# Order of the expert-weight loads, and the place of the last extra-block step, in a fused decoder-layer kernel on one core

## The chip, the core and the metric

The kernel runs on one core of one Trainium2 chip. The metric is the device time of one execution in microseconds; three runs of the kernel before gave 829.72, 830.15 and 831.86 us, so its median is 830.15 us. Lower is better.

## What is computed

One decoder layer for 512 prompt tokens and 64 sample tokens (576 in all), float32. A mixer (convolution and sparse attention) comes first; the change touches only what follows it, a mixture of 32 experts with two experts for each token:

```python
eid = g_star[:, None] * EXP_PER_GROUP + top_i
comb = jnp.sum(jax.nn.one_hot(eid, N_EXPERTS) * w_tok[..., None], axis=1)
hid = jax.nn.silu(jnp.einsum('nd,edf->nef', xf, w_gate)) * jnp.einsum('nd,edf->nef', xf, w_up)
y = jnp.einsum('nef,efd->nd', hid * comb[..., None], w_down)
```

`w_gate`, `w_up` and `w_down` of one expert are 1024 x 128 floats each, 512 KB, so an expert is three loads and 1.57 MB, and all of them 50.3 MB.

## The kernel before

The code orders each engine's instructions by hand and joins them by semaphores. After the mixer the router runs (logits on PE, choices on DVE), and the 1152 (token, expert) pairs are sorted into blocks of 64 rows. Block numbers 0 to 31 are the first blocks of the experts; numbers from 32 on ("over" blocks) hold the rows of experts that have more than 64. One step handles two blocks, `x = 2p` and `x = 2p + 1`, so 18 usual steps (`NUSUAL`) handle blocks 0 to 35. Which pair of blocks a step handles stands in `STEPS` (L136): steps 0 to 6 take pairs 0 to 6, step 7 takes pair 16 (blocks 32 and 33), steps 8, 9, 10 take pairs 7, 8, 9, step 11 takes pair 17 (blocks 34 and 35), and steps 12 to 17 take pairs 10 to 15. The numbers here count steps from 0; counted from 1, the extra-block steps are the 8th and the 12th.

On PE a step is: `turn` (L2524, transposes of the gathered rows), `gates_ups` (L2534, 32 matmuls), `hidden` (L2540) and `downs` (L2550). `gates_ups(p)` comes ahead of `downs(p - 1)`. A turn waits for its gathered rows, `gates_ups` for the gate and up weights of both blocks, `downs` for their down weights. `busy` (L2479) fills PE's idle time with transposes that nobody reads. GpSimd (POOL) gathers the rows of a step four steps ahead (`rows_in`, L1064) and scatters each step's results (`rows_out`, L1069), both by indirect DMA.

Weights live in 11 homes, places in SBUF for one expert each (`home_w`, L427). Blocks 0 to 10 use homes 0 to 10, the later ones `block % 11`, and over block n uses home `n`; `in_home(x)` lists the earlier uses of the home of `x`. The first 11 experts are loaded while other work runs. The other loads are asked for by SP in one list, at the end of its program: `next_gate_up(x)` (L796) reads an expert number from SBUF, waits until `gates_ups` of the last user of the home is done, and issues two loads; `next_down(x)` does the same behind `downs` of that user, with one load. SP issues in order, so an ask that waits holds all that stand behind it. An over block may be empty or may find its expert's weights still in its home; then the ask issues nothing and only counts the semaphore up, but it still waits for the home first.

The list of before goes through x = 11, 12, 13, ..., 35, each `next_gate_up(x)` followed by `next_down(x - 2)`. In it x = 14 and 15 (step 7, homes 0 and 1) wait for steps 5 and 6, while x = 16 and 17 behind them need only homes that steps 1 and 2 have left.

Homes 7 and 8 overlap the buffer `xs2` of the normed rows, so their loads wait until these are written to DRAM (`s_scat`), and, L776, also until the gathers of steps 0 and 1 have landed (`s_xe[0]`, `s_xe[1]`).

With the inputs of the runs shown, SP's timeline has loads for x = 11, 12, 13, 16 to 21 and 23 to 35, and none for x = 14, 15 and 22 (blocks 32, 33 and 34). Block 35 (x = 23, home 3, whose down weights lie in the tile `oT`) is loaded.

Of the kernel before, what the change touches and what calls it, by code (L numbers as in the profile page):

```python
# [132 lines left out]
NPAIR = NBLK // 2  # L133
NUSUAL = NE // 2 + 2
AHEAD = 11
STEPS = list(range(7)) + [16, 7, 8, 9, 17] + list(range(10, 16))  # L136
MAX_OVER = 2 * T // BR
NOWHERE = 65536.0

# [1 line left out]
def build(nc, a):  # L141
    o = a["outs"]
    with ExitStack() as ctx:
        def sem(name):
            return ctx.enter_context(nc.semaphore(name))
# [265 lines left out]
        def blocks_of(p):  # L411
            return STEPS[p] if p < NUSUAL else p

# [4 lines left out]
        HOMES_W = len(gu_homes)  # L418
# [5 lines left out]
        def block_of(x):  # L424
            return 2 * blocks_of(x // 2) + x % 2

        def home_w(x):  # L427

            over = block_of(x) - NE
            return (block_of(x) if over < 0 else AHEAD + over if x < 2 * NUSUAL else x) % HOMES_W  # L430

        def in_home(x):
            return [y for y in range(x) if home_w(y) == home_w(x)]
# [84 lines left out]
        s_xe = [sem(f"s_xe{s}") for s in range(4)]  # L518
# [57 lines left out]
        def more_blocks(eng):  # L576

            n = 2 * NUSUAL - NE
            return eng.value_load(eid[0:1, n:n + 1], min_val=0, max_val=NE)
# [41 lines left out]
        def _(sp):  # L621
# [104 lines left out]
            def gate_up(x, e=None):  # L726
                for n, name in enumerate(("w_gate", "w_up")):
                    sp.dma_start(wgu[home_w(x)][:, n:n + 1, :, :].rearrange("p e k f -> p e (k f)"),  # L728
                                 a[name][0, expert_of(x) if e is None else e].rearrange("e (p k) f -> p e (k f)", p=P)).then_inc(s_we[home_w(x)], 16)

            def down(x, e=None):
                sp.dma_start(wdn[home_w(x)].unsqueeze(1), a["w_down"][0, expert_of(x) if e is None else e].rearrange("e f n -> f e n")).then_inc(s_wd[home_w(x)], 16)
# [40 lines left out]
            down(6)  # L773
            down(7)
            sp.wait_ge(s_scat, 16 * NT)
            for p in range(2):  # L776
                sp.wait_ge(s_xe[p], 16)
            gate_up(7)
            gate_up(8)
            down(8)  # L780
# [1 line left out]
            def over(x):  # L782
                n = block_of(x) - NE
                used = sp.value_load(eid[0:1, n:n + 1], min_val=0, max_val=NE)
                at = sp.value_load(eid[0:1, N_OVER + n:N_OVER + n + 1], min_val=0, max_val=NE - 1)
                return used, bass.ds(at, 1)

            def placed(x):
                at = sp.value_load(eid[0:1, 2 * N_OVER + x:2 * N_OVER + x + 1], min_val=0, max_val=NE - 1)
                return None, bass.ds(at, 1)  # L790

            def freed(x, what):
                take(sp, J_MOE + 4 * (in_home(x)[-1] // 2) + what)
# [3 lines left out]
            def next_gate_up(x):  # L797
                asked[x] = used, e = over(x) if block_of(x) >= NE else placed(block_of(x))
                freed(x, 1)
                if used is None:  # L800
                    gate_up(x, e)
                    return
                sp.nop(nofuse=True)
                with sp.If(used < NE):
                    gate_up(x, e)
                with sp.Else():
                    sp.sem_inc(s_we[home_w(x)], 32)

            def next_down(x):
                used, e = asked[x]  # L810
                freed(x, 3)
                if used is None:
                    down(x, e)
                    return
                sp.nop(nofuse=True)
                with sp.If(used < NE):
                    down(x, e)
                with sp.Else():
                    sp.sem_inc(s_wd[home_w(x)], 16)

            sp.wait_ge(s_eid, 3)
            for x in range(HOMES_W, 2 * NUSUAL):
                next_gate_up(x)
                if x - 2 >= HOMES_W:
                    next_down(x - 2)
            next_down(2 * NUSUAL - 2)
            next_down(2 * NUSUAL - 1)
            more = more_blocks(sp)
            with sp.If(more < NE):
                sp.wait_ge(s_eid, ALL_OWNERS)  # L830
                for x in range(2 * NUSUAL, 2 * NPAIR):
                    _, e = over(x)
# [1841 lines left out]
```

## Time and profile before

| | before |
|---|---|
| median of three runs | 830.15 us |
| the profiled execution | 829.96 us |
| its span in the profile | 828.2 us |
| PE busy | 767.1 us (93%) |
| expert steps, first `gates_ups` to the end of the last one | 654.9 to 791.2 us |
| 16 DMA engines, moved over the whole span | 135.32 MB, mean 163 GB/s |
| moved between 620 and 832 us | 59.25 MB, mean 279 GB/s |

The span is what the profiler sees of one execution; 1.8 us of the time lie outside it. PE's busy share includes the filler transposes, and a stage with many waits hides in a mean of 93%, so the stage from 640 us on has to be read by itself: first the chain of waits, then the queues that stand behind it.

### The profile page before, as it was taken

To read this page: it belongs to the slowest core of one execution; us is meant where nothing else is said; L and a number is where in the kernel's file an instruction comes from. 1 tells how busy PE (TensorE), PEld (TensorE's weight loads), DVE (VectorE), ACT (ScalarE), POOL (GpSimd) and SP (SyncE) were. 2 spreads that over 40 slices of the span, in tenths; PEclk is the share of its full clock that TensorE was granted. 3 is DMA by queue.
4 is the path that set the end of the run, shared out by engine and by line. 5 is a ranking of instruction groups with operands and counts; after the bars stand their busy time and mean duration, and the time that the engine had idled before them with its cause. 6 is when DMAs were issued, how large, how long until landed. Compare 5 with 4: busy or idle time off the path is not lost.

```text
span 828.2 us, 11728 instructions
## 1 busy us (share of the span) xinstructions
PE 767.1 (93%) x4533; PEld 537.9 (65%) x4533; DVE 372.8 (45%) x810; ACT 204.0 (25%) x437; POOL 169.2 (20%) x268
## 2 busy tenths in 40 slices
PE   5999999999899989999999999999997999788674
PEld 3657778878666667777767777764456855454431
DVE  2201999894588868103036532223146522121106
ACT  3000112131466641215245430001121122111113
POOL 2338548030000024000025210010000222121100
PEclk9999999999999999999999999999999999999977
DMA  9686546178000025521235279306216775999836
GB/s 310 165 36 189 150 103 159 46 224 257 1 1 2 1 64 144 181 73 51 77 93 163 80 188 360 124 12 268 102 60 246 240 261 165 388 408 407 354 148 236
DMA packets 91378, 135.32 MB, mean 163 GB/s; under 512 B 29493, under 2 KB 64465, under 8 KB 90159
## 3 DMA queue, kind: packets, MB, share of 16 engines
q1 hardware_dynamic: 75599, 97.74, 35.6%
q0 software_dynamic: 11104, 32.71, 13.6%
q10 hardware_dynamic: 4616, 4.08, 1.6%
q8 instruction: 38, 0.62, 0.3%
q14 instruction: 21, 0.17, 0.1%
HBM read 127.80 MB, written 20.61 MB: 179 GB/s over the span
## 4 chain that ended last, share of the span: by engine, by line
PE 79%; DMA 7%; DVE 6%; SPq 4%; issue 2%; ACT 1%; ACTq 0%; DVEq 0%; POOL 0%; POOLq 0%
PE ps L1995 18%; PE ps L2187 15%; PE ps L2455 7%; PE ps L2019 5%; PE ps L2534 5%; PE ps L2095 4%; DMA keep<-w_up 2%; PE ps L2230 2%; PE ps L2550 2%; DMA mgT<-w_up 2%; PE ps L2205 2%; PE ps L2218 2%; SPq L728 2%; DMA arena<-yscratch 2%; PE ps L2479 1%
## 5 line engine op out<-in xcount | busy, mean ns | idle before, releaser
L2187 PE MATMUL ps<-xT,keep 128*128 128x288 f32 x512 | 126.9, 407 | 0.8 <-ACT h L1250 0.5
L2187 PEld LDWEIGHTS ps<-xT,keep 128*128 128x128 f32 x512 | 96.5, 190 | 27.4 <-ACT h L1250 0.9
L1995 PE MATMUL ps<-xT,arena 128*128 128x288 f32 x384 | 95.6, 408 | 1.1 <-DVE keep L1536 1.1
L1995 PEld LDWEIGHTS ps<-xT,arena 128*128 128x128 f32 x384 | 72.1, 190 | 20.7 <-issue 1.3
L1443 DVE SCALAR_TENSOR_TENSOR cv<-keep,cv 128x512 f32<-128x512 f32 x120 | 83.7, 746 | 1.4
L2455 PE MATMUL ps<-arena,xT 128*128 128x512 f32 x128 | 57.0, 597 | 0.0
L2534 PE MATMUL ps<-keep,mgT 128*64 128x256 f32 x224 | 39.7, 407 | 7.9 <-DMA keep<-w_up 5.5
L2019 PE MATMUL ps<-mgT,xT 128*128 128x512 f32 (+1 forms) x128 | 43.9, 502 | 0.0
L1024 POOL TENSOR_SCALAR keep<-keep,pmod 128x64 f32<-128x64 f32 x16 | 7.8, 505 | 176.3 <-PE ps L2230 120.0
L2455 PEld LDWEIGHTS ps<-arena,xT 128*128 128x128 f32 x128 | 23.6, 190 | 27.2 <-issue 27.1
L1069 POOL DMA_INDIRECT yscratch<-cv,slots_of x18 | 18.0, 1001 | 108.7 <-PE ps L2524 78.1
L2534 PE MATMUL ps<-arena,mgT 128*64 128x256 f32 x224 | 31.0, 400 | 8.7 <-DMA arena<-w_up 7.1
L1931 DVE TENSOR_TENSOR arena<-ps,cv 128x128 f32<-128x128 f32 x18 | 5.3, 292 | 74.1 <-ACT cv L1339 74.1
L2019 PEld LDWEIGHTS ps<-mgT,xT 128*128 128x128 f32 x128 | 24.5, 193 | 18.5 <-issue 15.7
L1321 ACT ACTIVATE keep<-h 128x1024 f32<-128x1024 f32 (+1 forms) x5 | 5.3, 1058 | 125.0 <-DVE h L1745 73.6
L2534 PEld LDWEIGHTS ps<-keep,mgT 128*64 128x64 f32 x224 | 23.6, 147 | 16.7 <-issue 8.3
L1188 ACT ACTIVATE arena<-ps,arena 128x128 f32<-128x128 f32 (+3 forms) x64 | 32.9, 528 | 0.8
L1171 ACT ACTIVATE mgT<-ps 128x288 f32<-128x288 f32 x32 | 13.1, 410 | 79.9 <-PE ps L2187 79.9
L1995 PE MATMUL ps<-cv,keep 128*128 128x288 f32 x128 | 32.4, 407 | 0.0
L1339 ACT ACTIVATE cv<-ps 128x128 f32<-128x128 f32 x18 | 5.0, 277 | 108.4 <-PE ps L2534 108.4
L2534 PEld LDWEIGHTS ps<-arena,mgT 128*64 128x64 f32 x224 | 19.8, 143 | 15.8 <-issue 7.5
L1552 DVE TENSOR_REDUCE arena<-ps 128x2 f32<-128x768 f32 (+3 forms) x24 | 25.0, 1042 | 10.5 <-PE ps L2208 10.5
(437 smaller groups left out, 1323.4 us busy)
## 6 DMA issues: line engine op xcount, KB each, us to landing
keep<-w_in SPq DMA_DIRECT2D x16, 512.0 KB, 3.9
arena<-w_down SPq DMA_DIRECT2D x15, 512.0 KB, 12.6
arena<-w_gate SPq DMA_DIRECT2D x13, 512.0 KB, 5.9
arena<-w_up SPq DMA_DIRECT2D x13, 512.0 KB, 7.9
keep<-w_gate SPq DMA_DIRECT2D x12, 512.0 KB, 11.0
keep<-w_up SPq DMA_DIRECT2D x12, 512.0 KB, 13.4
h<-x_prompt SPq DMA_DIRECT2D x8, 512.0 KB, 5.8
arena<-w_in SPq DMA_DIRECT2D x8, 512.0 KB, 8.7
```

What stands on the lines that cost most here:

```text
L728: sp.dma_start(wgu[home_w(x)][:, n:n + 1, :, :].rearrange("p e k f -> p e (k f)"), a[name][0, expert_of(x) if e is None else e].rearrange( ...
L1069: pool.indirect_dma_start(a["yscratch"][0:2 * T, :], bass.IndirectOffsetOnAxis(ap=slots_of[:, 1, blocks_of(p):blocks_of(p) + 1], axis=0), ...
L1188: nc.scalar.activation(x.prob[:, g, k], x.scores[:, g, k], ACT.Exp, bias=x.stat(0)[:, g, b:b + 1], accum_out=x.stat(1)[:, g, b:b + 1]).the ...
L1443: V.scalar_tensor_tensor(cv[:, c, 0:SEQ], aP[:, c, k:k + SEQ], wdw[:, c, k:k + 1], cv[:, c, 0:SEQ], ALU.mult, ALU.add).then_inc(s_tap[c], 1)
L1552: V.tensor_reduce(x.stat(0), x.by_branch(x.scores), AX.X, ALU.max, negate=True).then_inc(s_max, 1)
L1995: last = mm(tokens(j)[:, b, :], weights(k), halves(x[:, k, :])[:, b, :], start=k == 0, stop=k == n_k - 1)
L2019: last = mm(slot(j)[:, lo:hi], xT[:, k, i * P:(i + 1) * P], wkv[:, k, lo:hi], start=k == 0, stop=k == KD - 1)
L2095: last = mm(strides_at(out[g])[:, lo:hi], w1_row[x][r, :], XT[r, x, lo:hi], start=x == 0, stop=x == 15)
L2187: last = mm(out[:, 0:half], wmg[n // 2 % 3][:, k, :], xT[:, k, (n % 2) * half:(n % 2 + 1) * half], start=k == 0, stop=k == KD - 1, skip_gr ...
L2205: mm(x.scores[:, g, b * x.nk:(b + 1) * x.nk], qrot[hd, x.c, qc], kT[hd, br, 0:x.nk], start=b == 0, stop=False, skip_group_check=True)
L2455: last = mm(slot(j)[:, 0:512], xT[:, k, i * P:(i + 1) * P], wo[half][:, k, :], start=k == 0, stop=k == KD - 1, skip_group_check=True)
L2534: last = mm(slot(j + 1)[u * BR:(u + 1) * BR, 0:2 * F], xeT[p % 2][:, k, u * BR:(u + 1) * BR], wgu[home_w(2 * p + u)][:, :, k, :], start=k ...
```

## The change

It does three things. The pair 17 (blocks 34 and 35) moves from step 11 to step 9, and pairs 8 and 9 move one step later. The wait of SP for the gathers of steps 0 and 1 ahead of the loads of homes 7 and 8 is taken out. And the list of asks is sorted: a gate-up ask by the last user of its home, a down ask by that user plus 2.

```diff
-STEPS = list(range(7)) + [16, 7, 8, 9, 17] + list(range(10, 16))
+STEPS = list(range(7)) + [16, 7, 17] + list(range(8, 16))
@@
             down(7)
             sp.wait_ge(s_scat, 16 * NT)
-            for p in range(2):
-                sp.wait_ge(s_xe[p], 16)
             gate_up(7)
             gate_up(8)
             down(8)
@@
             sp.wait_ge(s_eid, 3)
-            for x in range(HOMES_W, 2 * NUSUAL):
-                next_gate_up(x)
-                if x - 2 >= HOMES_W:
-                    next_down(x - 2)
-            next_down(2 * NUSUAL - 2)
-            next_down(2 * NUSUAL - 1)
+            asks = [(in_home(x)[-1], x, next_gate_up) for x in range(2 * NUSUAL) if in_home(x)]
+            asks += [(in_home(x)[-1] + 2, x, next_down) for x in range(2 * NUSUAL) if in_home(x)]
+            for _, x, ask in sorted(asks, key=lambda one: one[:2]):
+                ask(x)
```

Written out, the sorted list begins (g is a gate-up ask, d a down ask): g11 g12 d11 g13 d12 g16 d13 g17 d16 g20 d17 g21 d20 g22 d21 g23 d22 g24 d23 g25 g14 d24 g15 d25 d14 g18 d15 g26 d18 g27 g19 d26 d27 g30 d19 g28 g29 d30 d28 g31 and so on to d35. In the new numbering x = 18 and 19 are blocks 34 and 35, and x = 19 uses home 3, whose last user is x = 16 in step 8.

## Rows read from the trace of the kernel before

**Rows 1.** Instructions of line 728, the gate and up loads: their waiters, issue to landing.

```profile
  PE ps L2534: 18.7, 9
DMA to landing us min/median/max: 4.3/11.5/18.8
```

**Rows 2.** Chain of waits, 700 to 832 us: start, duration (us), what.

```profile
732.75 18.77 DMA keep<-w_up
...
768.75 17.17 DMA mgT<-w_up
...
786.05 5.13 PE ps L2534 x32
```

**Rows 3.** Chain of waits, 655 to 700 us.

```profile
664.46 1.72 PE ps L2550 x8
...
667.33 3.60 PE ps L2534 x32
...
693.19 3.60 PE ps L2534 x32
```

**Rows 4.** Timeline of SP: start, duration (us), engine, line, operation.

```profile
651.39 0.33 SPq L728 DMA_DIRECT2D keep<-w_gate  x1
...
658.71 0.35 SPq L728 DMA_DIRECT2D keep<-w_gate  x1
...
666.53 31.02 SPq L732 DMA_DIRECT2D arena<-w_down  x3
698.31 0.34 SPq L728 DMA_DIRECT2D arena<-w_gate  x1
...
768.75 2.95 SPq L728 DMA_DIRECT2D mgT<-w_up  x1
...
774.03 1.01 SPq L732 DMA_DIRECT2D mgT<-w_down  x1
```

**Rows 5.** Stretches: PE, PEld, DVE, ACT, POOL busy; PE clock, DMA share, GB/s.

```profile
655.00:660.00 5.00, 3.87 (x35) 2.41 (x34) 2.24 (x7) 0.28 (x1) 0.00 (x0) 1.00 0.97 339
660.00:665.00 5.00, 5.00 (x44) 3.30 (x44) 1.63 (x3) 0.28 (x1) 0.00 (x0) 1.00 0.97 374
665.00:670.00 5.00, 5.00 (x41) 3.06 (x39) 1.69 (x3) 1.19 (x2) 1.99 (x2) 1.00 1.00 370
...
680.00:685.00 5.00, 5.00 (x43) 2.85 (x41) 1.52 (x2) 0.45 (x2) 2.02 (x2) 1.00 0.35 113
...
700.00:705.00 5.00, 5.00 (x41) 2.53 (x38) 1.22 (x2) 0.87 (x2) 2.02 (x2) 1.00 0.96 301
...
735.00:740.00 5.00, 5.00 (x41) 2.78 (x40) 1.52 (x2) 0.61 (x2) 2.02 (x2) 1.00 1.03 408
...
770.00:775.00 5.00, 5.00 (x41) 3.03 (x37) 0.29 (x1) 0.87 (x2) 0.00 (x0) 1.00 1.03 410
```

**Rows 6.** DMA issues with KB and us to landing: those at 590 and 774.0 us.

```profile
arena<-w_gate SPq DMA_DIRECT2D x1, 512.0 KB, 3.4
...
mgT<-w_down SPq DMA_DIRECT2D x1, 512.0 KB, 16.5
```

**Rows 7.** DMA queues, 620 to 832 us: packets, MB, share of the engines.

```profile
q0 software_dynamic: 5184, 9.45, 12.7%
```

**Rows 8.** Timeline of PE, with the idle time ahead and its releaser.

```profile
709.92 5.36 PE L2534 MATMUL ps<-arena,mgT 128*64 128x256 f32 x32 [3.80 <-DMA arena<-w_up]
...
769.60 3.67 PE L2534 MATMUL ps<-arena,mgT 128*64 128x256 f32 x32 [2.42 <-DMA arena<-w_up]
```

**Rows 9.** DMA issues at 629.5, 632.4 and 644.7 us: KB, us to landing.

```profile
xscratch<-keep SPq DMA_DIRECT2D x1, 512.0 KB, 4.8
...
xT<-w_down SPq DMA_DIRECT2D x2, 512.0 KB, 6.9
...
keep<-xscratch,slots_of POOLq DMA_INDIRECT x1, 4.6
```

**Rows 10.** Chain of waits: filler transposes ahead of step 0.

```profile
642.44 8.95 PE ps L2479 x66
```

## The prediction

> **What bounds the kernel now.** I read the chain of waits first. From step 1 to step 7 it runs through PE alone: `gates_ups` of step 2 starts at 667.33 and of step 6 at 693.19, so a step takes 25.86 / 4 = 6.47 us, 3.60 of it `gates_ups` [rows 3]. From step 8 on the chain goes through loads in flight: 18.77 and 17.17 us between the issue of an up load and the matmul that reads it [rows 2]. The group of line 728 says what that costs: PE waited 9 times, 18.7 us in all, for gate and up weights [rows 1]. By start times it is a little more. Step 7 is due at 693.19 + 6.47 = 699.66 and step 17 at 699.66 + 64.7 = 764.4; it starts at 786.05 [rows 2], 21.7 us late, and its `gates_ups` takes 5.13 instead of 3.60, another 1.5. That is 23.2 us in all.
>
> Next comes the reason why the weights are late. In SP's timeline three down loads, of x = 11, 12 and 13, share one row from 666.53 on for 31.02 us, and the next gate load follows at 698.31 [rows 4]. Between them stand the asks for x = 14 and 15, which load nothing but wait for steps 5 and 6. In that stretch the DMA engines move 113 GB/s at a share of 0.35; when many loads are queued they move 408 to 410 at 1.03 [rows 5]. So some 30 us of transfer time are left unused ahead of a stretch that the transfers bound.
>
> **The transfer rate.** From 698.31 to the landing of the last down load at 774.03 + 16.5 = 790.5 [rows 4, 6], 19 experts = 57 loads = 29.9 MB land. The software queue (gathers and scatters) moves 9.45 MB in 36 transfers [rows 7], 0.2625 MB each; 12 scatters and 8 gathers of it fall here, 5.25 MB. A single load lands 3.4 us after its issue on idle engines [rows 6] and needs 0.524 / 0.410 = 1.3 of them, so 2.1 are latency. 35.1 MB in 92.2 - 2.1 = 90.1 us is 390 GB/s, with a thinner start in it (301 GB/s from 700 to 705 [rows 5]). I take 400 for a queue that is never empty, between this 390 and the 410 of the full stretches.
>
> **The new list, and what it does to steps 0 to 8.** The first asks, g11 and g12, are issued at 658.71 as before [rows 4]. d11 waits for `downs(0)`, done at 664.46 + 1.72 = 666.2, and g13, free at 664.5, stands behind it. So the engines run dry and start again at about 666.5 + 2.1 = 668.6. From then each step frees six loads and moves one gather and one scatter: 3.15 + 0.52 = 3.67 MB, 9.2 us at 400 GB/s, against 6.47 us of PE. The queue fills and stays full. Steps 5, 6 and 8 read x = 11 to 17, among the first nine loads of it, done by about 684, and step 8 is due at 706.1: no wait. g14 and g15 count up as soon as steps 5 and 6 are through (690.3 and 696.8, if SP isn't held). SP is held when the queue is full: the 2.95 us of the up load at 768.75 [rows 4] are such a hold, and the longest flight is 18.8 us [rows 1], about 12 loads. By that the 28th load, d24, just ahead of g15, goes out near 695, still ahead of the 696.8. Step 7, due at 699.66, keeps some 2 us of slack; this cover costs its overrun one to one if it is gone.
>
> **The new wait, at step 9.** Step 9 now reads x = 19 (block 35), which is loaded, and whose home 3 is left by step 8 only when its `gates_ups` ends, at 706.1 + 3.6 = 709.7. In the kernel before three steps lay between the two. g19 is the 34th and 35th load behind d11: eleven gate-up and twelve down loads, with x = 14, 15 and 18 empty, give 2 x 10 + 9 = 29 up to d25, and g26, g27, g19 six more. All are in one queue that is served about in order, so x = 19 lands when 35 loads = 18.35 MB and 16 gathers and scatters = 4.2 MB have moved: 22.55 MB / 0.400 = 56.4 us behind 668.6, at **725.0**. Step 9 was due at 712.6, so PE waits 12.4 us. Behind that wait on PE stand `downs(8)` and every later step; behind `downs(8)` stands d19, home 3's down weights, and behind d19 in SP's list g28, g29 and the rest. After a wait of 3.80 us `gates_ups` took 5.36 instead of 3.67, while 2.42 us cost nothing [rows 8]; in the long wait I count the 1.7.
>
> Here a rule bears on it. The up loads fly up to 18.8 us [rows 1], as a queue served in order would make them. The Trainium skill, page "DMA: Bandwidth & Descriptors", section "Queues, rings and completion order", says that each DMA engine consumes a ring's descriptors in ring order and takes turns between rings; by that rule, the trace agrees, a load at the tail of SP's queue can't be hurried. The same page, under "Specifications", gives an HBM limit of about 358 GB/s per core; rows of this case show 408 to 410, and the measurement decides. By 358 the sum would be 63.0 us for 56.4 and the time 827.6.
>
> **Steps 10 to 17.** Step 17 starts at 725.0 + 6.47 + 1.7 + 7 x 6.47 = 778.5, and its `gates_ups` ends at 782.1 at full clock. Do the loads keep up? d26, d27 and g30 are behind x = 19 and through at about 731.5. d19 is freed by `downs(8)` at 725.0 + 5.3 + 1.9 = 732.2 and lands 3.4 to 4.3 us later, by 736.5; `downs(9)` needs it at 736.8. So it fits, with next to no slack; 0 to 1 us, I take 0. Then 21 loads remain up to g35, paced by steps 9 to 12: at 1.6 us each (0.524 / 0.400 and a share of the software queue) from 734.3 they end at about 768, against 778.5. No further wait.
>
> **Homes 7 and 8.** Five loads move from 651.39 [rows 4] to about 634.3, when the last row block has landed (629.5 + 4.8), behind two loads issued near 632.4 with 6.9 us to landing, so through by about 639.5 [rows 9]. They end near 639.5 + 5 x 1.3 = 646. The first gather is issued at 644.71 and lands 4.6 us later, at 649.3 [rows 9]; the filler transposes keep PE until 642.44 + 8.95 = 651.4 [rows 10]. So at most one load lies across the first gather, 1.3 us, and 2 us cover it: cost 0, up to 1 us without that cover. Gain by itself: none for steps 3 and 4, which had no wait. It empties the queue ahead of g11 and g12; those end sooner, but into the dry spell before 668.6. The gathers of the moved steps change only the column that they read, and an ask costs the same instructions as before.
>
> **Sum.** The end of `gates_ups` of step 17 moves from 786.05 + 5.13 = 791.18 to 782.1, by -9.1 us: 23.2 of waits and slow clock go, 12.4 + 1.7 = 14.1 come. What follows (last scatters, read-back, final norm) is 38.8 us in the profiled execution and unchanged. 829.96 - 9.1 = 820.9 for the profiled execution; the median lies 0.2 above it, so **821.1**.
>
> **Rivals.**
> (a) The queue is slower. In the three stretches from 655 to 670, with few loads queued and gathers between, the rate is 339, 374 and 370, mean 361 [rows 5]. At that, 22.55 MB take 62.5 us, x = 19 lands at 731.1, and the time is 827.2. For it speaks that gathers and scatters run all through the new stretch; against it the 408 with one of each in it.
> (b) Slower: the same wait, worse. It eats the whole gain if x = 19 lands after 725.0 + 9.1 = 734.1, that is at a rate below 22.55 / 65.5 = 344 GB/s. At the 301 of 700 to 705 [rows 5] it lands at 743.5 and the time is 839.6. Against it: that stretch held a thin queue.
> (c) The wait is short: the queue is shallower than I count, or a late load overtakes. If g19 lands 7.5 us after its issue at 710 (between the 4.3 and the median 11.5 of rows 1), step 9 starts at 717.5, 7.5 earlier: 813.6. Against it: the long flights of rows 2.
> (d) It doesn't do what it says: something other than the asks of x = 14 and 15 holds SP, and its loads still start at 698. Then 830 or more, since step 9 would wait besides. The 31 us row [rows 4] lies exactly between the two steps, which leaves little room for it.
>
> **How the numbers follow.** Forecast 821.1 with its own range of 817 to 825 (x = 19 landing between 721, the rate of 410 with no dry spell, and 729): 0.60. (a), 825 to 830: 0.18. (c), below 817: 0.13. (b), above 830: 0.06. (d): 0.03. The range of 8 in 10 takes half of (c) and most of (a): 814.5 to 828.0. A measurement of this kernel tells 0.3%, 2.5 us, from no change. Faster than 827.7: the forecast, (c), and two thirds of (a), 0.85; within 0.3%: the rest of (a) and some of (b) and (d), 0.09; slower 0.06.
>
> **What would show it.** Right: no gap in SP's loads from 666 to 697; no wait of PE for weights up to step 8; one wait of some 12 us ahead of step 9 with block 35's up load as releaser, and then none; the next `gates_ups` at 5.3 us. Homes 7 and 8 loaded from 634 and step 0 at 654.9 as before. Wrong: a wait before step 8 (SP held, x = 15 late), one at `downs(9)` (d19), a step 9 that starts before 721 or after 729, or a load bound in steps 14 to 17.

## The result: 826.91 us, 0.36% faster, and the profile after

Seven runs of the changed kernel gave 825.16 to 827.82 us, median **826.91**; seven of the kernel before beside them 828.08 to 831.86, median 829.72. The ratio is 0.9964 with a 95% interval of 0.9951 to 0.9978. So the gain is real, 2.8 us, and less than a third of the 9.1 us that were forecast.

| | before | after |
|---|---|---|
| median of seven runs | 829.72 us | 826.91 us |
| span of the profiled execution | 828.2 us | 824.2 us |
| start of step 0's `gates_ups` to the end of step 17's | 136.3 us | 132.9 us |
| moved over the whole span | 135.32 MB | 135.32 MB |

The third line is the one to compare between profiles: step 0 starts anywhere between 653.9 and 656.4 us in the profiles of this study, by differences in the stages ahead of it that no run here looks into. `gates_ups` stands in line 2530 here.

The waits of the stage from 640 us on, as "engine line <- releaser: us in total, times, longest", answer [rows 1]. Nine waits for loads have become one, and a new kind has come, for SP:

```profile
PE ps L2530 <- DMA arena<-w_up: 10.8, 1, 10.8
PE ps L2530 <- SPq L805: 5.0, 1, 5.0
```

The timeline of PE, at steps 7, 8 and 9, answers [rows 8]:

```profile
703.91 6.40 PE L2530 MATMUL ps<-keep,mgT 128*64 128x256 f32 x32 [4.98 <-SPq L805]
...
713.10 3.67 PE L2530 MATMUL ps<-arena,mgT 128*64 128x256 f32 x32
...
730.43 5.11 PE L2530 MATMUL ps<-arena,mgT 128*64 128x256 f32 x32 [10.78 <-DMA arena<-w_up]
```

Step 7 starts 5.0 us late and its matmuls take 6.40 us instead of 3.67; step 9 starts 10.8 us late and takes 5.11.

The chain of waits, answering [rows 2, 3], tells what step 7 stood behind. From 684.89 on it runs through SP's issues, then through one load, and from 730.43 to the end of step 17 through PE alone (lines 782 and 783 read the expert numbers of an over block):

```profile
683.13 1.74 PE ps L2546 x8
684.89 2.82 SPq L732
...
688.47 1.48 SPq L728
690.05 1.80 SPq L728
...
698.13 2.29 SPq L728
700.46 0.27 SPq L782
...
702.98 0.26 SPq L783
...
703.91 6.40 PE ps L2530 x32
...
718.87 11.42 DMA arena<-w_up
730.43 5.11 PE ps L2530 x32
...
738.41 3.60 PE ps L2530 x32
...
783.35 3.67 PE ps L2530 x32
```

SP's timeline, answering [rows 4]. The 31 us hole is gone, and loads go out at every step. But from 684.89 on most issues themselves take 1 to 3 us where 0.33 is usual, six of them with 10 to 12 earlier loads still in flight: I read this as SP held by a full queue. The 28th load of the new list, d24, is the first of the two in the row at 702.04:

```profile
634.16 0.33 SPq L728 DMA_DIRECT2D keep<-w_gate  x1
...
657.98 0.36 SPq L728 DMA_DIRECT2D keep<-w_gate  x1
...
665.48 0.33 SPq L732 DMA_DIRECT2D arena<-w_down  x1
...
684.89 2.82 SPq L732 DMA_DIRECT2D xT<-w_down  x1
...
702.04 2.19 SPq L732 DMA_DIRECT2D mgT<-w_down  x2
...
718.87 0.72 SPq L728 DMA_DIRECT2D arena<-w_up  x1
...
737.57 0.33 SPq L732 DMA_DIRECT2D oT<-w_down  x1
738.85 0.34 SPq L728 DMA_DIRECT2D arena<-w_gate  x1
```

Line 805 is the instruction that counts an empty ask up. For x = 15 it comes after d24, at 703.8, and step 7 had been ready since 698.9. Not all of this is the queue: the last held issue ends at 700.42, and the 3.3 us behind it go to SP's own instructions for x = 14 and 15, the reading of their expert numbers above all, and to the issue of d24.

The stretches, with the same columns as [rows 5] (the last is GB/s). The transfers run nearly full from 675 to 730 (360 GB/s at the least, from 715 to 720), and then, behind step 9's wait, fall to 74:

```profile
665.00:670.00 5.00, 5.00 (x45) 3.38 (x43) 1.51 (x2) 0.83 (x2) 2.04 (x2) 1.00 0.66 215
670.00:675.00 5.00, 5.00 (x38) 2.81 (x36) 1.81 (x3) 1.47 (x3) 1.26 (x2) 1.00 0.95 321
...
680.00:685.00 5.00, 5.00 (x40) 2.61 (x37) 1.08 (x2) 0.98 (x3) 1.91 (x2) 1.00 1.03 417
...
700.00:705.00 5.00, 1.09 (x6) 0.81 (x8) 0.20 (x1) 0.00 (x0) 1.31 (x2) 0.77 1.03 411
705.00:710.00 5.00, 5.00 (x29) 3.16 (x28) 0.00 (x0) 0.00 (x0) 0.00 (x0) 0.55 1.03 412
...
730.00:735.00 5.00, 4.57 (x30) 3.11 (x32) 0.00 (x0) 0.00 (x0) 0.00 (x0) 0.66 0.45 179
735.00:740.00 5.00, 5.00 (x39) 2.90 (x37) 1.81 (x3) 1.47 (x3) 1.01 (x1) 1.00 0.25 74
```

And what the two queues moved between 667 and 731 us, from the first loads of the new list to the landing of block 35 (q1 is SP's queue, q0 the software queue; packets, MB, share):

```profile
DMA packets 7761, 25.02 MB, mean 391 GB/s; under 512 B 1666, under 2 KB 1666, under 8 KB 7756
...
q1 hardware_dynamic: 5452, 19.88, 79.7%
q0 software_dynamic: 2304, 5.08, 20.2%
```

### The profile page after: what moved, and what is told of

It is laid out like the page before. It is cut to its first block, busy times and chain, and to the rows that moved or that the text cites. A ratio compares the mean times of both kernels' runs of the same rounds, so it can differ in the third digit from the quotient of the medians.

```text
span 824.2 us, 11727 instructions
## 1 busy us (share of the span) xinstructions
PE 765.6 (93%) x4533; PEld 534.0 (65%) x4533; DVE 372.9 (45%) x810; ACT 204.0 (25%) x437; POOL 168.9 (20%) x268
## 2 busy tenths in 40 slices
DMA packets 91378, 135.32 MB, mean 164 GB/s; under 512 B 29493, under 2 KB 64465, under 8 KB 90159
## 4 chain that ended last, share of the span: by engine, by line
PE 83%; DVE 6%; DMA 4%; SPq 3%; issue 2%; ACT 1%; ACTq 0%; DVEq 0%; POOL 0%; POOLq 0%
PE ps L1991 18%; PE ps L2183 15%; PE ps L2530 7%; PE ps L2451 7%; PE ps L2015 5%; PE ps L2091 4%; PE ps L2546 3%; PE ps L2226 2%; PE ps L2201 2%; PE ps L2214 2%; DMA arena<-yscratch 2%; PE ps L2520 1%; PE ps L2475 1%; DMA arena<-w_up 1%; PE ps L2287 1%
## 5 line engine op out<-in xcount | busy, mean ns | idle before, releaser
L2530 PE MATMUL ps<-arena,mgT 128*64 128x256 f32 x224 | 30.8, 397 | 10.8 <-DMA arena<-w_up 10.8
L2530 PEld LDWEIGHTS ps<-arena,mgT 128*64 128x64 f32 x224 | 18.5, 143 | 19.2 <-issue 11.9
```

The lines of the kernel that those rows point to most:

```text
L2530: last = mm(slot(j + 1)[u * BR:(u + 1) * BR, 0:2 * F], xeT[p % 2][:, k, u * BR:(u + 1) * BR], wgu[home_w(2 * p + u)][:, :, k, :], start=k ...
```

## The experiments

Each ratio is to the kernel before, timed beside that run. "0 to 17" is the third line of the table above; like the waits, it is read from one profiled execution, which can lie 1 to 2 us off the median. Where the start of step 9 is compared between runs, it counts from the start of step 0's `gates_ups`.

| kernel | median us | ratio to before (95%) | step 7 waits | later waits for loads | 0 to 17, us |
|---|---|---|---|---|---|
| changed | 826.9 | 0.9964 (0.9951 to 0.9978) | 5.0 | 10.8 at 9 | 132.9 |
| e1, gather wait back | 827.3 | 0.9967 (0.9952 to 0.9982) | 5.2 | 11.1 at 9 | 134.8 |
| e2, old steps | 828.8 | 0.9980 (0.9966 to 0.9995) | 5.5 | 11.7 at 14 | 134.4 |
| e3, early empties | 827.3 | 0.9966 (0.9949 to 0.9982) | 0 | 18.5 at 9 | 134.7 |
| e4, both | 828.4 | 0.9981 (0.9968 to 0.9994) | 0 | 6.4 at 11, 10.1 at 14 | 134.4 |
| f3, homes alone | 830.1 | 1.0008 (0.9992 to 1.0025) | 0 | eight, 16.2 in all | 135.7 |
| f4, steps alone | 837.5 | 1.0091 (1.0070 to 1.0113) | 0 | eight, 21.7 in all, steps 8 to 17 | 142.5 |
| g1, block 35 not loaded | 813.4 | 0.9792 (0.9772 to 0.9812) | 4.8 | 0 | 120.5 |
| g2, block 35 ahead | 822.8 | 0.9901 (0.9884 to 0.9918) | 0 | 11.1 at 9 | 129.3 |
| f1, release is need | 814.7 | 0.9817 (0.9794 to 0.9841) | 0 | 2.5, 1.7, 2.5 at 15 to 17 | 119.2 |
| f2, same, late empties | 813.7 | 0.9816 (0.9792 to 0.9840) | 4.8 | 0 | 120.6 |
| g3, gates before downs | 809.2 | 0.9746 (0.9729 to 0.9763) | 2.1 | 1.2 at 17 | 116.0 |

### The three parts of the change

**e1: the changed kernel with the wait for the gathers put back.**

```diff
             sp.wait_ge(s_scat, 16 * NT)
+            for p in range(2):
+                sp.wait_ge(s_xe[p], 16)
             gate_up(7)
```

> The changed kernel with one of its three parts undone: SP waits again for the gathers of steps 0 and 1 ahead of the loads of homes 7 and 8. Theory (the part only keeps the queue shorter when the new list starts): the five loads go out near 651 again, the loads of x = 11 and 12 land some 2 us later, SP is held some 2 us longer ahead of step 7 and block 35 lands as much later; 828 to 830 us against 826.9. Rival (the part matters by itself, since gathers and loads share the engines): step 0 starts within 0.3 us of the same time either way, but if the gathers were slowed by the early loads it would start 1 us earlier here, and the time falls to 826 or less.

Measured 827.33 us, 0.4 above the changed kernel and inside either's spread: neither the 828 to 830 of the theory nor its rival's 826 or less. The profiled execution, which has 134.8 us from 0 to 17, is one of its two slowest (829.44 us).

**f3: the kernel before with that wait taken out, and nothing else.**

```diff
-            for p in range(2):
-                sp.wait_ge(s_xe[p], 16)
```

> The kernel before with one part of the change alone: the wait for the first gathers ahead of the loads of homes 7 and 8 taken out. Theory: five loads move from 651 to 634, into a time when the engines are idle; nothing waited for them, so 829.5 to 830.5, no change. Rival (they shorten the queue of the bound stretch): SP's hold at the asks of x = 14 and 15 until 697 hides that too, unless loads behind 698 start earlier, 827 or less.

Measured 830.05 us, ratio 1.0008: no change. The part is worth nothing by itself, and by the medians at most a fraction of a microsecond beside the new list.

**f4: the kernel before with the new order of steps alone.**

```diff
-STEPS = list(range(7)) + [16, 7, 8, 9, 17] + list(range(10, 16))
+STEPS = list(range(7)) + [16, 7, 17] + list(range(8, 16))
```

> The kernel before with the order of steps alone: pair 17 in step 9, the list of asks still in the order of x. Theory: SP reaches x = 18 and 19 right behind x = 16 and 17; the ask of x = 19 waits for the gates of step 8 (about 713.6), holding all loads behind it, while the engines run empty, and step 9 waits for a load asked then: slower than before by 3 to 10 us, 833 to 840. Rival (the transfers bound it anyway): 829 to 831.

Measured 837.47 us, ratio 1.0091, slower, as the theory had it. SP's timeline has the hold, 9 us between two issues, at the ask of x = 19:

```profile
707.76 0.34 SPq L732 DMA_DIRECT2D oT<-w_down  x1
716.80 0.33 SPq L728 DMA_DIRECT2D arena<-w_gate  x1
```

**e2: the changed kernel with the old order of steps.** Its diff is f4's the other way round.

> The changed kernel with the old STEPS: pair 17 (blocks 34 and 35) back in step 11, the sorted list and the early homes kept. Theory (the wait ahead of step 9 is the price of a home that step 8 leaves and step 9 needs): that wait of 10.8 us and the slow clock behind it, 1.5, go; step 7 keeps its 5.0 and 2.8. New in exchange: blocks 24 and 25 (step 14) are asked for only behind step 11 and behind up to twelve other loads, some 0 to 5 us of wait at step 14. Together 814.6 to 820. Rival (the transfers bound the end anyway, wherever the steps stand): the wait returns in steps 11 to 17 in full and the time stays 825 to 828.

Measured 828.84 us: neither the gain of the theory nor, quite, its rival. The wait at step 9 went as expected, but the new one at step 14, which I had put at 0 to 5 us, is 11.7 and its matmuls are slow besides (6.5 us). Blocks 24 and 25 use homes 2 and 3, which pair 17 leaves; with pair 17 in step 11 they are asked for behind the loads of x = 30 to 34, which are needed later.

So neither part is the change: with the old list the new place of the pair costs about 8 us. Beside the new list it is worth 1.9 us by the medians (828.8 - 826.9) and 1.3 by the ratios, whose intervals overlap, so that this gain isn't clear of the noise.

### Which wait is it?

**e3: the changed kernel with the empty asks of x = 14 and 15 two places earlier.**

```diff
-asks = [(in_home(x)[-1], x, next_gate_up) for x in ...
+asks = [(in_home(x)[-1] - 2 * (x in (14, 15)), x, next_gate_up) for x in ...
```

> The changed kernel with the two gate-up asks that load nothing (x = 14 and 15) two places earlier by their sort key, ahead of the loads for x = 24 and 25. Theory (step 7 waits because SP is held at a full queue before it can count x = 15 up): the wait of 5.0 us ahead of step 7 and its slow matmuls (6.4 for 3.6 us) go entirely, step 7 starts near 699. If the wait ahead of step 9 is set by the bytes queued ahead of block 35, that wait grows by most of it and the time is 824 to 826. Rival (the two waits are independent): step 9 keeps its 10.8 us and the time is 819.

Measured 827.25 us, 1.3 above the theory's range. Step 7 starts on time and takes 3.67 us, so its wait came from the place of the empty asks in the list, behind asks that were held. But nothing is won, and step 9 waits 18.5 us. PE's timeline:

```profile
699.24 3.67 PE L2530 MATMUL ps<-keep,mgT 128*64 128x256 f32 x32
...
730.75 6.52 PE L2530 MATMUL ps<-arena,mgT 128*64 128x256 f32 x32 [18.52 <-DMA arena<-w_up]
```

Step 9 starts 76.9 us behind step 0 here and 76.3 in the changed kernel, though g19 was issued 59.7 us behind step 0 here and 64.4 there. So 4.6 us between the asks made no difference to the landing: in both kernels the same loads stood ahead of block 35, and the queue still had them to move.

**e4: both edits, the old order of steps and the early empty asks.**

> Both edits: pair 17 in step 11 and the empty asks earlier. Theory: no wait at steps 7 to 10, step 11 is due near 725 and block 35 lands 727 to 730, so 2 to 5 us there, then some wait at step 14; the loads bound the end: the last up load near 766 to 768. 811 to 817. Rival (steps 7 and 9 together only move one transfer-bound wait to the end): 820 or more.

Measured 828.40 us, a miss again, with waits at steps 11 and 14:

```profile
733.36 6.30 PE L2530 MATMUL ps<-arena,mgT 128*64 128x256 f32 x32 [6.40 <-DMA arena<-w_up]
...
765.60 5.55 PE L2530 MATMUL ps<-arena,mgT 128*64 128x256 f32 x32 [10.12 <-DMA arena<-w_up]
```

Two more stretches of e4 say what was wrong with the idea that the transfers bound the end. The loads are nearly done when step 14 begins (the last down load lands at 773.0), and three more steps of PE at 6.5 us follow in which hardly anything is left to load:

```profile
765.00:770.00 5.00, 4.40 (x24) 2.84 (x26) 0.00 (x0) 0.00 (x0) 0.00 (x0) 0.56 0.41 168
770.00:775.00 5.00, 5.00 (x39) 2.92 (x37) 1.53 (x3) 1.47 (x3) 0.64 (x1) 1.00 0.08 31
```

**g2: early empties, and the ask of x = 19 ahead of those of x = 26 and 27.**

```diff
+  ... in_home(x)[-1] - 2 * (x in (14, 15)) - 2.5 * (x == 19) ...
```

> The changed kernel with early empty asks and with the gate-up ask of x = 19 ahead of those of x = 26 and 27 in the list, so four loads less stand before it. Theory (a load lands when what stands ahead of it has been served): step 9's wait, 18.5 us with early empties alone, falls by some 4 to 6 us, block 35 landing at 725 to 727, and the time to 821 to 824 from 827.3. Rival (loads in flight are served side by side, so place hardly matters): it lands at 729 or later, 826 to 828.

Measured 822.77 us. Step 9 starts 71.3 us behind step 0, 5.6 sooner than in e3, for four loads less ahead of it; at 0.524 MB and 410 GB/s four loads are 5.1 us:

```profile
726.39 6.56 PE L2530 MATMUL ps<-arena,mgT 128*64 128x256 f32 x32 [11.06 <-DMA arena<-w_up]
```

So the place in the queue counts, and the rival, 826 us or more, falls.

**g1: the changed kernel without the loads for block 35.**

```diff
                 freed(x, 1)
+                if x == 19:
+                    sp.sem_inc(s_we[home_w(x)], 32)
+                    return
```

and likewise in `next_down`.

> The changed kernel without the three loads for block 35 (x = 19), whose rows are then multiplied by the weights that home 3 still holds; everything else is left. Theory (the wait ahead of step 9 is that one load's place in the queue, and no other load is late after it): the wait of 10.8 us and 1.5 of low clock go, the 5.0 and 2.8 of step 7 stay, later steps have no wait for loads; 814 to 817. Rival (the stretch is bound by all bytes, 3.9 us of which are gone): 822 to 824.

Measured 813.43 us, 13.5 below the changed kernel and 0.6 below the theory's range. The wait at step 9 and its slow matmuls are 10.8 + 1.4 = 12.2 of it, and no other wait for a load comes up. The 5.0 us at step 7 stay. The last microsecond or so isn't placed. Nor is it the 3.9 us of bytes that are saved: f2 below loads everything and is as fast. So the one expert, needed one step after its home comes free, costs the changed kernel 13.5 of the 16.3 us by which g1 is below the kernel before.

### An order in which homes are released as they are needed

**f1.** Pair 17 moves to step 12, and the pair that needs its homes, 12, goes last:

```diff
-STEPS = list(range(7)) + [16, 7, 17] + list(range(8, 16))
+STEPS = list(range(7)) + [16] + list(range(7, 11)) + [17, 11, 13, 14, 15, 12]
```

with the early empties of e3.

> The changed kernel with another order of steps, chosen so that homes are released in the order in which they are needed: pair 16 in step 7, pairs 7 to 10, pair 17 in step 12, then pairs 11, 13, 14, 15 and, last, pair 12, whose homes 2 and 3 pair 17 leaves; and the empty gate-up asks of x = 14 and 15 two places earlier. Theory (the end of all loads, about 765 us, is set by their bytes; each order so far then let 3 to 8 steps of PE follow a load that stood late in the queue): no wait up to step 12, a short one there for block 35 (landing about 731), and step 17 starts within 3 us of the last up load, 765 to 769; 809 to 814 us. Rival (the queue gives no more than it did): a wait of 10 us or more returns somewhere, 822 or more.

Measured 814.67 us, ratio 0.9817, 0.7 above the range expected. Nothing waits up to step 14, nor step 12, where a short wait was expected; then three short waits, the last of which is step 17 for the last up load:

```profile
763.82 0.40 PE L2530 MATMUL ps<-keep,mgT 128*64 128x256 f32 x1 [1.65 <-DMA mgT<-w_up]
...
771.99 3.24 PE L2530 MATMUL ps<-arena,mgT 128*64 128x256 f32 x28 [2.52 <-DMA arena<-w_up]
```

**f2: the same without the early empties.**

> The same order of steps without moving the empty asks. Theory: SP, held at the full queue, counts x = 15 up 5 us late, step 7 waits 5 us and runs its matmuls at the low clock; here no later wait for a load swallows that, since the loads reach step 12 just in time, so it costs 2 to 7 us against the same order with early empties: 812 to 819. Rival (the loads bound the end so tightly that a wait at step 7 is free): within 1 us of it.

Measured 813.72 us: no worse than f1, so the rival was right. Step 7 waits 4.8 us, and then no step waits for a load; the loads gain in that wait what f1 pays for at steps 15 to 17.

```profile
705.70 6.52 PE L2530 MATMUL ps<-keep,mgT 128*64 128x256 f32 x32 [4.78 <-SPq L805]
...
772.94 2.38 PE L2530 MATMUL ps<-arena,mgT 128*64 128x256 f32 x20 [0.43 <-issue]
```

**g3: f2, with the gate-up asks of a step ahead of the down asks of the step before it.**

```diff
-(in_home(x)[-1], x, next_gate_up) ... (in_home(x)[-1] + 2, x, next_down)
+(in_home(x)[-1] // 2 * 2, x, next_gate_up) ... (in_home(x)[-1] // 2 * 2 + 3, x, next_down)
```

> The order of steps in which release is need, and within each step the gate-up asks of the step just ended ahead of the down asks of the step before, which come free 1.7 us later. Theory (the queue starts 1.7 us sooner and every load behind with it, and the loads bound the last steps): 0.5 to 2.5 us below the 813.7 to 814.7 of the same order of steps, 811.5 to 813.5. Rival (the last steps are bound by PE once step 7 has waited): unchanged, 813.5 to 815.

Measured **809.21 us**, ratio 0.9746: the best of all, and 2.3 us better than the theory's best. g13 goes out 6.2 us after step 0's `gates_ups` ends instead of 8.8 in f1. Most of the rest is at step 7: its wait is 2.1 us and its matmuls stay at 3.67 us, where f2 has 4.8 + 2.9:

```profile
702.77 3.67 PE L2530 MATMUL ps<-keep,mgT 128*64 128x256 f32 x32 [2.12 <-SPq L805]
...
768.11 3.67 PE L2530 MATMUL ps<-arena,mgT 128*64 128x256 f32 x32 [1.16 <-DMA arena<-w_up]
```

## Why the prediction was right about the wait at step 9, and wrong in its size and about step 7

**What bounds the kernel, and what the new list does.** Right. The hole in SP's loads closed, the nine waits for loads went (a new, longer one came), steps 1 to 6 wait for nothing, and the transfers run full where they idled.

**The new wait at step 9.** Right in its place and in its cause, and shown by g1, which takes the load away and gets 13.5 us back.

**The term that was mis-sized: block 35's landing.** The prediction put it at 725.0; it was 730.4 in a profile whose step 0 starts 0.7 us earlier, so it is 6.1 us late. e3 is the kernel that the sum described, with no wait at step 7, and it starts step 9 at 730.75 too. By the profile its 0 to 17 is 134.7 us where the forecast makes 136.3 - 9.1 = 127.2. Of these 7.5 us 6.7 are this term, counted from step 0, and 1.2 the slow matmuls behind it, 2.9 us for the 1.7 counted; the steps behind gave 0.4 back. Its median, 827.25 us, is 6.2 above the forecast 821.1. The trace has where the 6 us come from. The prediction counted 35 loads and 16 transfers of a mean size, 22.55 MB; between 667 and 731 us 25.02 MB were moved. The software queue moved 5.08 MB where the sum had 4.2, which is 2.2 us at 400 GB/s: the mean size doesn't hold for the early steps. SP's queue moved 19.88 MB, 37.9 loads for 35. The queue is served only about in order; loads issued behind block 35's were partly moved when it landed, and these 1.5 MB are 3.8 us. The rate, 391 for 400 GB/s, adds 1.4, and the window that the line covers is wider than the stretch of the sum by about as much.

**The step that failed outright: "Step 7 keeps some 2 us of slack".** The working put the issue of d24 near 695, and SP issued it at 702.04, so x = 15 was counted up at 703.8 and step 7 waited 5.0 us, with 2.7 more for slow matmuls. The prediction named this cover and what its overrun costs, but took it as held. I reckoned the landing of the load twelve places ahead, the 16th, d20, at 694 by 1.6 us a load; it landed 19.7 us after its issue at 680.43, at 700.1, which makes 2.0 us a load from 668. The stretch starts thin, with 215 and 321 GB/s to 675. Two more terms were mis-sized: SP was held at 10 to 12 loads in flight, mostly 10 or 11, where the working had 12, and the working had nothing for SP's own instructions between two asks, most of the 3.3 us behind the last held issue. How much each is worth, no run separates.

**How the two add up.** They don't. The changed kernel loses 5.0 + 2.7 at step 7, but then waits only 10.8 + 1.4 at step 9 for the 12.4 + 1.7 of the forecast. In e3 the 7.7 us at step 7 go and those at step 9 grow by 9.2, to 18.5 + 2.9. Both waits stand ahead of the same landing. So the failure at step 7 cost nothing that a run shows (e3 is no faster, f1 no faster than f2); what put the time outside the forecast's range is the size of the landing term.

**The rest.** Steps 10 to 17 wait for no load, as forecast. d19 went out at 737.57 and landed at 740.9, 1.1 us ahead of `downs(9)` at 742.0. Homes 7 and 8 at no gain was right (f3). Of the rivals (a), 827.2 us with block 35 at 731.1, came out in its time, and by luck: its reason, a mean rate of 361 GB/s, did not. The rate was 391, and more bytes took its place. The Trainium skill, page "DMA: Bandwidth & Descriptors", section "Queues, rings and completion order", says that on each DMA engine descriptors are consumed in ring order. g2 agrees in the main, 5.6 us for four places, but only loosely: loads issued behind block 35's were partly moved when it landed (37.9 loads for 35).

## What to carry to other kernels

When a stage is bound by loads into homes that are used again, ask for each load at which step its home is released and at which it is needed, and order the steps so that the two orders agree; here that was worth 13 us (f2) on top of the 3 of the change. A wait that goes at one step comes back at the next one that stands ahead of the same landing, so count waits up to that landing and not one by one (e3). And in a list that one engine issues in order, an entry that only counts a semaphore up is late by every hold ahead of it: here 5.0 us, until it stood two places earlier.

## What the runs showed of the hardware that I had not expected

What the next 32 matmuls cost is not set by the length of PE's wait alone. They take 3.67 us otherwise. In the profiles here they kept 3.67 after every wait of up to 2.24 us; after 2.28 to 2.55 us they took 3.67 in four cases and 5.13 to 5.36 in five; after 2.75 us and more 4.97 to 6.56, and not more after the longer wait: 5.05 after 5.48 us (e2), 6.50 after 4.78 (g1), 5.11 after 10.78. So the 1.7 us that the prediction took from one row was too little for some waits. A costly wait of 2.3 us, in f4:

```profile
721.64 5.19 PE L2534 MATMUL ps<-arena,mgT 128*64 128x256 f32 x32 [2.28 <-DMA arena<-w_up]
```

The granted clock shows where it goes. In the changed kernel it was 0.55 from 705 to 710 us, while step 7's matmuls took 6.40 us, and 0.66 from 730 to 735, when step 9's took 5.11. In e3 it was 0.50 for all of the stretch from 725 to 735 us, that is 1.2 of 2.4 GHz.

SP was held with about 11 loads of 512 KB in flight: at the first long issue, 684.89, ten loads issued before it had yet to land, and loads of that time flew up to 19.7 us.
